# Reordering weight preparation and regrouping the down-projection in a two-layer encoder step

## The chip, the cores and the metric

The kernel runs on one core of one Trainium2 chip. Time is device microseconds of that core for the whole program, both layers included. It is given as the median of several runs; the profile is one profiled execution.

## What is computed

The reference is one step of a two-layer hybrid encoder on 544 frames (512 prompt frames and 32 sample frames), width 1024. Each layer does, in float32:

```python
a_in, a_gate, u, v, q, k, vv, g = split(x @ w_in)
y_a = silu(layer_norm(depthwise_conv31(a_in * sigmoid(a_gate))))
y_b = gelu(u) * spatial_gate(layer_norm(gelu(v)))
y_c = stick_breaking_attention(q, k, vv)
gates = sigmoid(g + b_gate)
merged = gates[0]*(y_a@w_branch[0]) + gates[1]*(y_b@w_branch[1]) + gates[2]*(y_c@w_branch[2])
x = layer_norm(ALPHA * x + merged @ w_out)
f_gate, f_val = split(x @ w_up)                      # 2 x 2816 columns
x = layer_norm(ALPHA * x + (gelu(conv3(f_gate)) * f_val) @ w_down)
```

## The kernel before

**Data.** Everything is held feature-major: 128 features on the partitions, 544 frames along the free side, worked in two halves of 272 (`HALF`, half 0 and half 1). Every large product is made of three matmuls per 128x128 weight tile (`three`, L1454): high weights by high data, high weights by low data, low weights by high data, where "high" is a rounded copy (`fp32r`) and "low" the remainder. So each chunk of weights has to be prepared after its transfer: ScalarE writes the high copy `wh` (`hi()`, L438) and VectorE then the remainder `wl = raw - wh` (`lo()`, L854). TensorE waits for `wl` once per chunk (`arrived()`, L1445).

**Queues.** The order of work on each engine is written out by hand. SyncE issues the chunks in order of use into three slots (`SLOTS = 3`); a chunk's transfer waits until TensorE has finished the chunk three places earlier. `hi()` and `lo()` take no argument: each call handles the next chunk in order of use. Where a call stands in an engine's program therefore decides what it is behind and what is behind it. When a call moves, all that changes is when that next chunk is prepared.

**Stages of a layer.** In order of use the chunks are: six for q, k, v; four for the GLU; four for u and v of the second branch ("uv0" to "uv3" below); then for each of three branches four pairs of a gate chunk (2048 columns, 96 matmuls) and a product chunk (1024 columns, 48 matmuls), with branches in the order B, C, A; four of the output projection; 22 of the up-projection; and four passes over `w_down`. A gate or product chunk is four units, one for each of the accumulator banks 0 to 3.

**The u, v stage.** VectorE runs the depthwise convolution here: four `tensor_scalar` (L1111) and then taps (L1026, four instructions for each tap), in portions `UV_TAPS = (2, 2, 0, 2)` for n = 0 to 3. The chunk that VectorE prepares at L1106 is uv2.

**The third branch (n = 2).** For the pair i, ScalarE turns the four gate banks into sigmoids (`gates`, L653; each also frees its bank). VectorE (`products`, L1176) multiplies them with the four product banks (L1197), adds them into `merged` (L1200), ScalarE makes the high copy of the sum (L677) and VectorE the low one (`low`, L1183 to L1187). Before the change VectorE's order is: product chunk 0's `lo`, the remainder of the convolution branch, the `lo` of gate chunk 1, `products(0)`, then for each further pair two `lo()` (its product chunk, the gate chunk after it) and `products`.

**The down-projection.** Each of the four passes is `down(h)` (L1792): half h, 512 output columns, 22 weight tiles of 512 columns in six groups `KGROUPS = (3, 4, 3, 4, 4, 4)`; a group of k tiles is 12k matmuls. Passes 0 and 1 are half 0, passes 2 and 3 half 1. The layer norm of a finished half runs beside the next passes. Its TensorE parts, `shift()` (L1493) and `moments()` (L1497), are put in by `middle()` after group j = 1 of passes 1, 2 and 3. `shift` leads to `centre` (L902, VectorE: L906, L908), `square_first` (ScalarE, L460) and `squares_open` (VectorE, L912). `moments` leads to `root` (ScalarE, L470 and L472), `variance` (L949), `off_mean` (L954), `inverse` (L958) and `norm` (L963) on VectorE. Between them stand the `hi()` and `lo()` calls for the coming groups (`his(n)`, `los(n)` are n of them).

Of the kernel before, what the change touches and what calls it, by code (L numbers as in the profile page):

```python
# [49 lines left out]
UV_TAPS, B_TAPS, C_FIRST, C_TAPS = (2, 2, 0, 2), 5, 5, 2  # L50
NEVER = -1e20
CONSTS = 14
KGROUPS = (3, 4, 3, 4, 4, 4)
SLOTS = 3

OUT_LAST = 41
# [52 lines left out]
def trunk(nc, adds, x_in, win, wbr, wout, wup, wdn, par_in, bc_in, sguw_in, kc_in, vc_in, gh_in, fh_in,  # L109
          y_out, k_out, v_out, glu_out, ffn_out, sgu_out):  # L110
    with ExitStack() as ctx:
# [321 lines left out]
        def _(act):  # L433
# [4 lines left out]
            def hi():  # L438

                if turn[0] == len(SIZES):  # L440
                    return
                s, n = SLOT[turn[0]], SIZES[turn[0]]
                turn[0] += 1
                act.wait_ge(raw_full[s], c.take(raw_full[s], 16))
                A(wh[s][:, 0:n], raw[s][:, 0:n], ACT.Copy).then_inc(hi_full[s], c.up(hi_full[s]))  # L445
# [129 lines left out]
            for l in range(DEPTH):  # L575
# [55 lines left out]
                for b in range(4):  # L631
                    n = STEPS + b
# [20 lines left out]
                def gates(i, n, after=None):  # L653

                    hi()
                    act.wait_ge(m_sum, c.seen(m_sum))
                    for b in range(4):
                        act.wait_ge(acc_full[b], c.take(acc_full[b]))
                        A(tmp[:, b, :], ps[b][:, 0:HALF], ACT.Sigmoid,  # L659
                                   bias=col(par, PAR["b_gate"] + 8 * BRANCHES[n] + 2 * i + b % 2)).then_inc(  # L660
                                       acc_free[b], c.up(acc_free[b]))
                        if after:
                            after(b)
                        if n == 2 and b == 2:
                            hi()

                def products(i, n):
                    if n < 2:
                        hi()
                    for b in range(4):  # L670
                        c.skip(acc_full[b])
                        c.skip(acc_free[b])
                        if n == 1:
                            c.skip(m_sum)
                        if n == 2:
                            act.wait_ge(m_sum, c.take(m_sum))
                            A(row(mh, 2 * i + b % 2, *((b // 2) * HALF, (b // 2 + 1) * HALF)),  # L677
                                       row(merged, 2 * i + b % 2, *((b // 2) * HALF, (b // 2 + 1) * HALF)),
                                       ACT.Copy).then_inc(m_hi, c.up(m_hi))
# [40 lines left out]
                def skip(bs_):  # L720
                    for b in bs_:
                        c.skip(acc_full[b])
                        c.skip(acc_free[b])
# [66 lines left out]
                def his(n):  # L790
                    for _ in range(n):
                        hi()
# [1 line left out]
                final = l == DEPTH - 1  # L794
                his(5)
                skip(range(4))
                his(3)
                square_first(0)
                his(3)
                square_last(0)  # L800
                his(3)
                root()
                his(2)
                if final:
                    y_even(0)
                    hi()
                else:
                    norm_out(0, "ln2_g", "ln2_b", range(0, 4))
                    hi()
                    norm_out(0, "ln2_g", "ln2_b", range(4, KT))  # L810
                skip(range(4))
                his(3)
                square_first(1)
                his(3)
                square_last(1)
                hi()
            root()
# [4 lines left out]
        def _(dve):  # L822
# [217 lines left out]
            for l in range(DEPTH):  # L1040
# [62 lines left out]
                        lo_second()  # L1103
                    skip((b,))
                attend(STEPS + 4)
                lo()  # L1106
                dve.wait_ge(acc_free[3], c.seen(acc_free[3]))
                dve.wait_ge(vec, c.seen(vec))
                for m in range(CT):
# [6 lines left out]
                for n in range(4):  # L1116
                    if n > 0:
                        skip(range(4))
                    for u in range(UV_TAPS[n]):
                        if n == 3 and u == 1:  # L1120
                            lo()
                        tap(at)
                        at += 1
                    if n == 2:

                        for t in range(5):
                            dve.wait_ge(tok_turned, c.take(tok_turned))
                            r = P if t < 4 else DEC
                            v.tensor_copy(ntok[0:r, t, :], bt[0:r, :]).then_inc(tok_full, c.up(tok_full))
                            dve.wait_ge(tok_full, c.seen(tok_full))  # L1130
                            v.bn_stats(bnst[0:r, t, :], ntok[0:r, t, :]).then_inc(vec, c.up(vec))
                            dve.wait_ge(vec, c.seen(vec))
                            v.bn_aggr(mv[0:r, t, :], bnst[0:r, t, :]).then_inc(vec, c.up(vec))
                            if t == 1:
                                lo()
# [40 lines left out]
                def products(i, n):  # L1176

                    for b in range(4):
                        skip((b,))
                    if n == 0:  # L1180
                        lo_first()

                    def low(b):  # L1183
                        t, cols = 2 * i + b % 2, (b // 2 * HALF, (b // 2 + 1) * HALF)
                        dve.wait_ge(m_hi, c.take(m_hi))
                        v.tensor_tensor(row(ml, t, *cols), row(merged, t, *cols), row(mh, t, *cols).bitcast(F32),
                                        ALU.subtract).then_inc(m_ready[b // 2], c.up(m_ready[b // 2]))  # L1187

                    for b in range(4):
                        t, cols = 2 * i + b % 2, (b // 2 * HALF, (b // 2 + 1) * HALF)  # L1190
                        dve.wait_ge(acc_free[b], c.seen(acc_free[b]))
                        dve.wait_ge(acc_full[b], c.take(acc_full[b]))
                        if n == 0:
                            v.tensor_tensor(row(merged, t, *cols), ps[b][:, 0:HALF], tmp[:, b, :], ALU.mult).then_inc(
                                acc_free[b], c.up(acc_free[b]))
                        else:
                            v.tensor_tensor(tmp[:, b, :], ps[b][:, 0:HALF], tmp[:, b, :], ALU.mult).then_inc(  # L1197
                                acc_free[b], c.up(acc_free[b]))
                            dve.wait_ge(acc_free[b], c.seen(acc_free[b]))
                            done = v.tensor_tensor(row(merged, t, *cols), row(merged, t, *cols), tmp[:, b, :], ALU.add)  # L1200
                            done.then_inc(m_sum, c.up(m_sum))
                        if b == 1 and n < 2:
                            if n == 0:
                                lo_second()
                            else:
                                lo()
                        if n == 2 and b == 1:
                            low(0)
                            low(1)
                    if n == 2:  # L1210
                        low(2)
                        low(3)

                products(0, 0)
                for i in range(3):
# [44 lines left out]
                ln_squares(CT, sqc)  # L1260
                lo()
                conv_lo(1)
                lo()
                products(0, 2)
                for i in range(3):
                    lo()
                    lo()
                    products(i + 1, 2)

# [112 lines left out]
                def los(n):  # L1382
                    for _ in range(n):
                        lo()
# [3 lines left out]
                for b in range(4):  # L1388
                    residual(b, b, 0)
                shift_sum(0)  # L1390
                los(3)
                centre(0)
                lo()
                squares_open()
                los(2)
                last_tiles(0)
                los(3)
                variance()
                for p in range(4):
                    off_mean(0, p)  # L1400
                lo()
                inverse()
                norm(0, 0)
                norm(0, 1)
                lo()
                norm(0, 2)
                norm(0, 3)
                if final:
                    for p in range(4):
                        y_odd(0, p)  # L1410
                    lo()
                else:
                    low_tiles(0, range(0, 4))
                    lo()
                    low_tiles(0, range(4, KT))
                for b in range(4):
                    residual(b, b, 1)
                shift_sum(1)
                los(3)
                centre(1)  # L1420
                lo()
                squares_open()
                los(2)
                last_tiles(1)
                lo()
            variance()
# [11 lines left out]
        def _(pe):  # L1438
# [179 lines left out]
            for r in range(DEPTH):  # L1618
# [173 lines left out]
                def down(h, middle=None):  # L1792
                    at = 0
                    for j, kn in enumerate(KGROUPS):
# [11 lines left out]
                                last.then_inc(acc_full[b], c.up(acc_full[b]))  # L1806
                        read.append(s)
                        at += kn
                        if middle and j == 1:
                            middle()  # L1810


# [80 lines left out]
```

## Time and profile before

| | |
|---|---|
| median of 3 runs | 1905.55 us (1898.85 to 1909.57) |
| the profiled execution | 1909.57 us, span of its instructions 1907.8 us |
| TensorE busy | 1837.0 us, 96% |
| VectorE busy | 1137.9 us, 60% |
| ScalarE busy | 770.1 us, 40% |
| mean granted TensorE clock | 0.983 of full speed |

The span is the time from the first to the last instruction. "Idle before" of a row is the time for which its engine had nothing running just ahead of it, and the arrow names what ended it. A granted clock of 1.00 is 2.4 GHz, 0.50 is 1.2 GHz. Matmuls overlap, so the time for many of them is read from the start of one to the start of a later one.

### The profile page before, as it was taken

How to read it: one execution, taken by the hardware profiler on the slowest of the kernel's cores; microseconds unless marked ns; L12 is line 12 of the kernel's file. 1: busy time of each engine (PE TensorE's matmuls, PEld its weight loads, DVE VectorE, ACT ScalarE, POOL GpSimd, SP SyncE). 2: the span in 40 equal slices, each digit the busy share in tenths (PEclk: the TensorE clock that was granted, in tenths of full speed). 3: DMA queues.
4: the chain of work that ended last, by engine and by line, in shares of the span. 5: the costliest groups of instructions: out<-in, count | busy, mean ns of one | idle time of the engine just before them, and what ended most of it. 6: DMA issues, size and time to landing. Idle time of an engine off the chain costs nothing.

```text
span 1907.8 us, 32749 instructions
## 1 busy us (share of the span) xinstructions
PE 1837.0 (96%) x14392; PEld 1786.0 (94%) x14392; DVE 1137.9 (60%) x1744; ACT 770.1 (40%) x1215; POOL 5.4 (0%) x20
## 2 busy tenths in 40 slices
PE   7999999989999999999999999999899999999997
PEld 7978999989999999999998889899899999999996
DVE  3256689765675444446642657997657754444466
ACT  3355332244355444434533543222534644444342
POOL 0000000000000000000000000000000000000000
PEclk9999999989999999999999999999899999999998
DMA  6311112212213222255533111222222222222543
GB/s 228 109 73 45 59 63 90 71 67 78 89 67 111 89 89 89 83 165 179 171 139 113 45 45 59 81 76 78 67 89 89 79 99 89 89 89 84 182 161 130
DMA packets 36366, 186.00 MB, mean 97 GB/s; under 512 B 7360, under 2 KB 11712, under 8 KB 17920
## 3 DMA queue, kind: packets, MB, share of 16 engines
q1 hardware_dynamic: 34560, 178.34, 27.4%
q10 hardware_dynamic: 1664, 5.57, 0.7%
q8 instruction: 113, 1.85, 0.4%
q14 instruction: 29, 0.24, 0.0%
HBM read 176.75 MB, written 7.15 MB: 96 GB/s over the span
## 4 chain that ended last, share of the span: by engine, by line
PE 77%; DVE 13%; ACT 5%; DMA 3%; issue 2%; ACTq 0%; DVEq 0%
PE acc L1456 23%; PE acc L1461 23%; PE acc L1462 23%; DVE acc L1026 6%; DVE wl L861 2%; DMA v_out<-vfm 1%; PE small L1577 1%; PE turned L1556 1%; PE score L1527 1%; ACT wh L445 1%; ACT xT L479 1%; ACT xh L480 1%; DMA xT<-x_in 1%; DMA raw<-win 1%; PE score L1529 1%
## 5 line engine op out<-in xcount | busy, mean ns | idle before, releaser
L1456 PE MATMUL acc<-xh,wh 128*128 128x272 f32 x2944 | 866.1, 294 | 22.9 <-DVE xl L828 8.3
L1461 PE MATMUL acc<-xl,wh 128*128 128x272 f32 x2944 | 854.9, 290 | 0.0
L1462 PE MATMUL acc<-xh,wl 128*128 128x272 f32 x2944 | 854.3, 290 | 0.0
L1456 PEld LDWEIGHTS acc<-xh,wh 128*128 128x128 f32 x2944 | 562.9, 191 | 28.4 <-DVE wl L861 10.2
L1461 PEld LDWEIGHTS acc<-xl,wh 128*128 128x128 f32 x2944 | 562.2, 191 | 0.3
L1462 PEld LDWEIGHTS acc<-xh,wl 128*128 128x128 f32 x2944 | 560.6, 190 | 0.0
L861 DVE TENSOR_TENSOR wl<-raw,wh 128x2048 fp32r<-128x2048 f32 (+2 forms) x157 | 325.2, 2071 | 244.9 <-ACT wh L445 244.8
L445 ACT ACTIVATE wh<-raw 128x2048 fp32r<-128x2048 f32 (+2 forms) x175 | 306.8, 1753 | 166.8 <-DMA raw<-wdn 114.5
L1456 PE MATMUL acc<-fhh,wh 128*128 128x272 f32 x704 | 204.7, 291 | 3.0 <-DVE xT L1274 1.8
L1462 PE MATMUL acc<-fhh,wl 128*128 128x272 f32 x704 | 202.6, 288 | 0.0
L1461 PE MATMUL acc<-fll,wh 128*128 128x272 f32 x704 | 202.4, 287 | 0.0
L1026 DVE SCALAR_TENSOR_TENSOR acc<-glu,par,acc 128x574 f32<-128x574 f32 x240 | 176.9, 806 | 0.1
L1328 DVE SCALAR_TENSOR_TENSOR cbuf<-gex,par,cbuf 128x546 f32<-128x546 f32 x44 | 34.5, 785 | 197.9 <-ACT cbuf L756 197.9
L1456 PEld LDWEIGHTS acc<-fhh,wh 128*128 128x128 f32 x704 | 132.5, 188 | 4.3 <-issue 2.0
L659 ACT ACTIVATE tmp<-acc,par 128x272 f32<-128x272 f32 x96 | 46.8, 487 | 222.4 <-PE acc L1462 222.3
L1461 PEld LDWEIGHTS acc<-fll,wh 128*128 128x128 f32 x704 | 132.4, 188 | 0.2
L1462 PEld LDWEIGHTS acc<-fhh,wl 128*128 128x128 f32 x704 | 132.3, 188 | 0.0
L985 DVE TENSOR_TENSOR_SCAN keep<-keep,zero 128x128 f32<-128x128 f32 (+4 forms) x68 | 57.7, 848 | 65.5 <-ACT beta L498 58.4
L1456 PE MATMUL acc<-mh,wh 128*128 128x272 f32 x256 | 74.9, 293 | 0.0
L1461 PE MATMUL acc<-ml,wh 128*128 128x272 f32 x256 | 73.8, 288 | 0.0
L1462 PE MATMUL acc<-mh,wl 128*128 128x272 f32 x256 | 73.5, 287 | 0.0
L765 ACT ACTIVATE fhh<-tmp 128x272 fp32r<-128x272 f32 x88 | 35.2, 430 | 81.9 <-DVE tmp L1356 42.2
(215 smaller groups left out, 2193.2 us busy)
## 6 DMA issues: line engine op xcount, KB each, us to landing
raw<-win SPq DMA_DIRECT2D x51, 1024.0 KB, 5.0
raw<-wup SPq DMA_DIRECT2D x44, 1024.0 KB, 4.9
raw<-wdn SPq DMA_DIRECT2D x32, 1024.0 KB, 4.9
raw<-wbr SPq DMA_DIRECT2D x24, 512.0 KB, 3.6
raw<-wdn SPq DMA_DIRECT2D x16, 768.0 KB, 4.2
raw<-wout SPq DMA_DIRECT2D x8, 1024.0 KB, 5.0
k_out<-k ACTq DMA_DIRECT2D x2, 1088.0 KB, 9.4
v_out<-vfm ACTq DMA_DIRECT2D x2, 1088.0 KB, 11.6
```

Source lines behind the costliest of these rows:

```text
L445: A(wh[s][:, 0:n], raw[s][:, 0:n], ACT.Copy).then_inc(hi_full[s], c.up(hi_full[s]))
L479: A(xT[:, t, dcol(h)], sq[:, t, :], ACT.Identity, scale=g_, bias=b_)
L480: A(xh[:, t, dcol(h)], sq[:, t, :], ACT.Identity, scale=g_, bias=b_).then_inc(lx_hi, c.up(lx_hi))
L659: A(tmp[:, b, :], ps[b][:, 0:HALF], ACT.Sigmoid, bias=col(par, PAR["b_gate"] + 8 * BRANCHES[n] + 2 * i + b % 2)).then_inc(acc_free[b], c.u ...
L765: A(row(fhh[b // 2], 2 * i + b % 2, 0, HALF), tmp[:, b, :], ACT.Copy).then_inc(f_hi, c.up(f_hi))
L861: v.tensor_tensor(wl[s][:, 0:n], raw[s][:, 0:n], wh[s][:, 0:n].bitcast(F32), ALU.subtract).then_inc(lo_full[s], c.up(lo_full[s]))
L985: v.tensor_tensor_scan(keep[b][:, T - w:T][:, ::-1], keep[b][:, T - w:T][:, ::-1], zero[:, 0:1].broadcast_to([P, w]), 1.0, ALU.mult, ALU.a ...
L1026: v.scalar_tensor_tensor(out=acc[:, m, :], in0=glu_at(m, j), scalar=col(par, PAR["conv_w"] + j * CT + m), in1=acc[:, m, :], op0=ALU.mult, ...
L1328: v.scalar_tensor_tensor(out=cbuf[:, m, :], in0=gex[:, m, 1:GEX - 1], scalar=col(par, PAR["fw"] + FT + t), in1=cbuf[:, m, :], op0=ALU.mult ...
L1456: first = mm(out, a, xs[0], start=start, stop=False)
L1461: mm(out, a, xs[1], start=False, stop=False)
L1462: return mm(out, b, xs[0], start=False, stop=stop)
```

## The change

It does four things. In the u, v stage VectorE's `lo()` at L1106 goes away and one is put after the third tap. In the third branch ScalarE's second `hi()` of each pair moves behind the fourth sigmoid, and VectorE's `lo()` for each next gate chunk (after the last pair: for the first chunk of the output projection) moves from ahead of `products` to its end. The groups of the down-projection become `(4, 2, 4, 4, 4, 4)`, and `middle()` follows group 0. Around it the `hi()` and `lo()` calls are redistributed, and two of the four `off_mean` of half 0 move behind the first two `norm`.

```diff
-KGROUPS = (3, 4, 3, 4, 4, 4)
+KGROUPS = (4, 2, 4, 4, 4, 4)
...
@@ ScalarE @@
                 def gates(i, n, after=None):
...
                         if after:
                             after(b)
-                        if n == 2 and b == 2:
-                            hi()
 
                 def products(i, n):
-                    if n < 2:
-                        hi()
+                    hi()
...
                 his(5)
                 skip(range(4))
-                his(3)
+                hi()
                 square_first(0)
-                his(3)
+                his(5)
                 square_last(0)
-                his(3)
+                hi()
                 root()
-                his(2)
+                hi()
                 if final:
                     y_even(0)
                     hi()
...
                     norm_out(0, "ln2_g", "ln2_b", range(4, KT))
+                his(3)
                 skip(range(4))
-                his(3)
+                hi()
                 square_first(1)
-                his(3)
+                his(5)
                 square_last(1)
                 hi()
@@ VectorE @@
                 attend(STEPS + 4)
-                lo()
...
                     for u in range(UV_TAPS[n]):
-                        if n == 3 and u == 1:
+                        if n and u == 1:
                             lo()
                         tap(at)
...
                     if n == 2:
                         low(2)
                         low(3)
+                        lo()
...
                 conv_lo(1)
-                lo()
                 products(0, 2)
                 for i in range(3):
-                    lo()
                     lo()
                     products(i + 1, 2)
...
                 shift_sum(0)
-                los(3)
+                lo()
                 centre(0)
                 lo()
                 squares_open()
-                los(2)
+                los(4)
                 last_tiles(0)
-                los(3)
+                lo()
                 variance()
-                for p in range(4):
-                    off_mean(0, p)
-                lo()
+                off_mean(0, 0)
+                off_mean(0, 1)
                 inverse()
                 norm(0, 0)
                 norm(0, 1)
                 lo()
+                off_mean(0, 2)
+                off_mean(0, 3)
                 norm(0, 2)
                 norm(0, 3)
...
                     low_tiles(0, range(4, KT))
+                los(3)
                 for b in range(4):
                     residual(b, b, 1)
                 shift_sum(1)
-                los(3)
+                lo()
                 centre(1)
                 lo()
                 squares_open()
-                los(2)
+                los(4)
                 last_tiles(1)
                 lo()
@@ TensorE @@
-                        if middle and j == 1:
+                        if middle and j == 0:
                             middle()
```

## Rows read from the trace of the kernel before

**Rows 1.** The page: busy time and share of the span, TensorE.

```profile
PE 1837.0 (96%) x14392; PEld 1786.0 (94%) x14392; DVE 1137.9 (60%) x1744; ACT 770.1 (40%) x1215; POOL 5.4 (0%) x20
```

**Rows 2.** TensorE's waits over the span: us, times, longest.

```profile
PE acc L1456 <- DVE wl L861: 6.9, 10, 1.9
```

**Rows 3.** Timeline, third branch, pair 1: start, duration, instruction, idle before.

```profile
452.03 2.29 DVE L861 TENSOR_TENSOR wl<-raw,wh 128x2048 fp32r<-128x2048 f32 x1 [5.25 <-ACT wh L445]
...
452.71 0.49 ACT L659 ACTIVATE tmp<-acc,par 128x272 f32<-128x272 f32 x1 [0.71 <-PE acc L1462]
...
458.55 0.29 PE L1456 MATMUL acc<-xh,wh 128*128 128x272 f32 x1
...
459.66 1.02 DVE L1186 TENSOR_TENSOR ml<-merged,mh 128x272 fp32r<-128x272 f32 x2
```

**Rows 4.** Timeline of TensorE, third branch, pair 0 and the start of gate chunk 1.

```profile
435.78 0.39 PE L1456 MATMUL acc<-yah,wh 128*128 128x272 f32 x1 [1.56 <-ACT tmp L659]
...
440.35 0.36 PE L1456 MATMUL acc<-xh,wh 128*128 128x272 f32 x1 [0.62 <-DVE tmp L1197]
```

**Rows 5.** Timeline, u, v stage: VectorE around L1106, TensorE's first matmul of uv2.

```profile
206.81 2.28 DVE L861 TENSOR_TENSOR wl<-raw,wh 128x2048 fp32r<-128x2048 f32 x1
209.01 2.04 DVE L1111 TENSOR_SCALAR acc<-glu,par 128x574 f32<-128x574 f32 x4
211.09 11.73 DVE L1026 SCALAR_TENSOR_TENSOR acc<-glu,par,acc 128x574 f32<-128x574 f32 x16
...
216.84 0.29 PE L1456 MATMUL acc<-xh,wh 128*128 128x272 f32 x1
```

**Rows 6.** Timeline, pass 1 of the down-projection from `shift` on.

```profile
855.72 0.62 PE L1495 MATMUL small<-st,mean_c 128*128 128x272 f32 x2
855.98 0.49 PE L1456 MATMUL acc<-fhh,wh 128*128 128x272 f32 x1
...
858.86 1.28 DVE L906 SCALAR_TENSOR_TENSOR xT<-xT,small 128x1088 f32<-128x1088 f32 x1
...
861.37 1.11 ACT L460 ACTIVATE tmp<-xT 128x1088 f32<-128x1088 f32 x1 [4.75 <-DVE xT L908]
862.39 1.90 ACT L445 ACTIVATE wh<-raw 128x2048 fp32r<-128x2048 f32 x1
...
864.32 2.29 DVE L861 TENSOR_TENSOR wl<-raw,wh 128x2048 fp32r<-128x2048 f32 x1 [2.99 <-ACT wh L445]
```

**Rows 7.** Timeline, pass 2 of the down-projection from `moments` on.

```profile
890.17 0.62 PE L1499 MATMUL small<-st,mean_d 128*128 128x272 f32 x2
...
890.88 0.49 PE L1456 MATMUL acc<-fhh,wh 128*128 128x272 f32 x1
...
891.48 1.28 ACT L472 ACT_TABLE_LOAD   x1
893.89 0.53 ACT L472 ACTIVATE st<-st,eps 128x272 f32<-128x272 f32 x1 [1.13 <-DVE st L949]
...
901.13 1.85 DVE L958 RECIPROCAL st<-st 128x272 f32<-128x272 f32 x1
903.01 1.36 DVE L963 TENSOR_TENSOR sq<-xT,st 128x544 f32<-128x544 f32 x2
```

**Rows 8.** TensorE's waits in passes 2 and 3, first layer.

```profile
884.06 0.39 PE L1456 MATMUL acc<-fhh,wh 128*128 128x272 f32 x1 [0.61 <-DVE wl L861]
...
915.59 0.36 PE L1456 MATMUL acc<-fhh,wh 128*128 128x272 f32 x1 [1.79 <-DVE xT L1274]
```

**Rows 9.** Windows: us, busy of PE, PEld, DVE, ACT, POOL, granted clock, DMA share, GB/s.

```profile
350.04:363.69 13.65, 13.65 (x96) 13.65 (x97) 8.49 (x13) 1.46 (x3) 0.00 (x0) 0.87 0.23 77
370.14:382.28 12.14, 12.14 (x96) 12.14 (x97) 8.49 (x13) 1.46 (x3) 0.00 (x0) 1.00 0.24 88
915.59:920.18 4.59, 4.59 (x37) 4.59 (x37) 4.27 (x6) 0.84 (x1) 0.00 (x0) 1.00 0.56 175
996.20:1003.10 6.90, 5.91 (x27) 5.92 (x28) 1.62 (x3) 0.00 (x0) 0.00 (x0) 0.51 0.01 2
```

## The prediction

> **What bounds the kernel now.** I read the page first: TensorE is busy for 96% of the span [rows 1], so a change can win at most its waits, and every new wait of TensorE is paid in full unless something later gives it back. Next the list of TensorE's waits: it waits for prepared weights (`wl`) only for 6.9 us in all [rows 2]. So nearly all chunks are now ready in time, and the question for each moved `hi()` or `lo()` is by how much it was early. That is read from timelines of the three stages that the change touches. I laid the end of each chunk's `lo` beside the start of TensorE's first matmul on it, before and after the move.
>
> Two durations recur. A `lo` of 2048 columns takes 2.29 us [rows 3]. TensorE takes 12.1 us for 96 matmuls at full clock, so 24 matmuls are 3.0 us and 48 are 6.0 [rows 9].
>
> **Third branch, VectorE.** Before, the `lo` of gate chunk i+1 stands ahead of `products(i)`: for gate chunk 2 it runs at 452.03 and TensorE needs it at 458.55 [rows 3], 4.2 us after its end. After the change it stands behind `products(i)`, and that ends only after TensorE's last unit of product chunk i has been multiplied, added, copied by ScalarE and lowered. The trace shows that tail: TensorE is through with the product chunk at 458.55, the last lowering ends at 459.66 + 1.02 = 460.68 [rows 3], 2.13 later. Then comes the `lo`, 2.29. TensorE has nothing to do meanwhile, since the very next matmul needs this chunk: 2.13 + 2.29 = a wait of 4.4 us. It happens for gate chunks 2 and 3 and for the first output chunk: 3 x 4.4 = 13.2.
>
> For gate chunk 1 something is given back. ScalarE's `hi` no longer stands ahead of the fourth sigmoid, so the last two units of product chunk 0 run on from 435.78 for 3.0 us, to 438.8 [rows 4]. Adding 4.4 gives 443.2, against 440.35 before [rows 4]: 2.9 us. Sum 16.1 a layer, 32.2 for both.
>
> **Third branch, ScalarE.** The moved `hi` now follows the fourth sigmoid, which ends at 452.71 + 0.49 = 453.2 [rows 3]. With 1.9 for the `hi` [rows 6] it is done at 455.1, ahead of the tail above. It costs nothing as long as the late `lo` covers it; were the `lo` still early, it would end at 457.4, still 1.1 before 458.55.
>
> **u, v stage.** uv2's `lo` ends at 209.1 now and is needed at 216.84 [rows 5]. It moves behind four L1111 (2.08 from start to start) and three taps, twelve L1026 at 11.73 / 16 = 0.73 us, 8.8 together [rows 5]. So it starts at 206.81 + 2.1 + 8.8 = 217.7 and ends at 220.0. TensorE waits 3.1 us, 6.2 for both layers. VectorE does the same work by the fourth tap, but the token statistics that follow are released by TensorE's transposes, which are then late too. I take nothing back.
>
> **Down-projection.** The total of tiles stays 22, so TensorE's own work does not change. What changes is the cover. The next preparation behind `shift` is a chain: two VectorE instructions, the squares, a `hi`, a `lo`, from 858.86 to 864.32 + 2.29 = 866.61, 7.75 us [rows 6]. Before, `centre` waited behind two more `lo`, for groups 2 and 3, and TensorE had those two groups (7 tiles) to work on. Now only one `hi` and `lo` (group 1) are ahead of it, and `his(5)` stands behind the squares, so group 2 itself ends the chain. `shift` ends 0.62 after its start; with 0.03 to the next engine the chain ends at 0.65 + 7.75 = 8.4. TensorE has group 1 alone, two tiles: 0.26 + 3.0 = 3.3. Wait: 5.1 us, in passes 1 and 3.
>
> In pass 2 the same with `moments`, counted from 890.17 [rows 7]. The table load for the root begins at 1.31 and takes 1.28, the root 0.53, the reciprocal 1.85, two `norm` 1.36: 6.4 with the small steps between. `variance` and the first two `off_mean` lie beside the table load. The `lo` of group 2 stands behind: 8.7. TensorE goes on at 0.71 with two tiles, to 3.7 [rows 7]. Wait: 5.0.
>
> Back come the waits at 884.06 and 915.59, 0.6 and 1.8 [rows 8]: `moments` comes a group earlier, VectorE has its norms done before pass 2 ends and reaches the residuals in time. The first of them recurs in the second layer, the second does not. So 15.2 a layer, 30.4, less 3.0: 27.4.
>
> Queues past which things move: SyncE's order is untouched. Each transfer waits for the group three back, so waits of TensorE only loosen it. Group 2 of pass 0, behind a shorter group, may come a few tenths late; I leave this in the range.
>
> **Sum of the waits.** 32.2 + 6.2 + 27.4 = 65.8 us, in 16 new waits of 2.9 to 5.1 us (eight, two and six).
>
> **The clock.** After a wait of 1.88 us ahead of 350.04 TensorE took 13.65 us for 96 matmuls at a granted clock of 0.87, against 12.14 at 1.00 [rows 9]: the wait was followed by a stretch at 1.2 GHz that cost 1.5. A longer wait shows a longer stretch: 6.90 us at 0.51, of which TensorE was busy 5.91 [rows 9], 3.0 lost. The wait of 1.79 ahead of 915.59 [rows 8] drew none: 1.00 behind it [rows 9]. For the new waits, all longer than these two short ones, I bound the price by 0 and 3.0 and take 2.2, between the two rows: 16 x 2.2 = 35. The Trainium skill, "TensorE: Matmul & The Clock Gate", Part 1, states that the throttled state is the default and that idle gaps bring it back. By that rule the sum has this term, and without it the time is that of the first rival; the window rows agree with the rule.
>
> **Total.** 65.8 + 35 = 101 on the profiled execution's own 1909.6 gives 2010.4. That execution is 4 us above the median of the runs, so for a median I say 2008.
>
> **Rivals.**
>
> *The clock hardly falls.* Then the waits alone are paid: 1905.6 + 66 = 1971, and with a third of the falls 1983. For it speaks the 1.79 us wait without a cost; against it that all new waits are longer. 0.08.
>
> *Late transfers on top.* Every wait releases slots later, and short group 1 leaves group 3 only 3.0 + 6.0 us for transfer, `hi` and `lo`. If each new wait drew another of 1 us and the clock cost 3.0 each, it would be 1905.6 + 66 + 16 + 48 = 2036. Against it: the new waits themselves give the transfers more time than they lose. 0.08.
>
> *Part of the waits is hidden.* If VectorE could begin the late `lo` while an instruction ahead of it waits, the third branch would cost nothing: 2008 - 32 - 18 = 1958. The idle 2.99 us ahead of the `lo` at 864.32, with the square sum behind it ready since 861.37 + 1.11, speaks against it [rows 6]: the engine held its order. The same page of the Trainium skill lists ScalarE and VectorE as strict first-in first-out. 0.03.
>
> *Faster.* The change frees `products` from standing behind a `lo` that waits for ScalarE (5.25 us idle at 452.03 [rows 3]). If this and the earlier moments were all that reached TensorE, it would win 440.35 - 438.8 = 1.5 at pair 0 of each layer, and the 3.0 below: 1905.6 - 6 = 1900. It decides at the end of TensorE's product chunk: the `lo` would have to end by then, so the tail of 2.13 + 2.29 us would have to fit ahead of the unit that it depends on. I see no way for it. 0.01.
>
> *No effect*, the moved calls being covered after all: 1905, 0.01.
>
> **How the numbers follow.** The main case, waits as counted and a clock term between 1.5 and 3.0 each, holds 0.79 and spans 1905.6 + 66 + 24 = 1995 to 1905.6 + 66 + 48 = 2020. A tenth either way in the waits widens it to 1988 and 2027. Reaching to the first and second rival gives 1983 to 2030. A change of 0.5% (9.5 us) is about what a measurement of this kernel can tell from none: faster 0.01, same 0.02, slower 0.97.
>
> **What would show it.** TensorE's waits for `wl L861` grow from 6.9 us to some 77, with waits of about 4.4 us at the start of gate chunks 2 and 3 and of the output projection, 5 us at group 2 of passes 1, 2 and 3, and 3.1 us at uv2. Behind most of them stands a stretch at half clock, and the mean granted clock falls to about 0.97. The waits at 884 and 915 are gone. I would be wrong if the first matmul of those chunks showed no idle time, or if the granted clock stayed at 1.00 behind them.

## The result and the profile after

| | before | after |
|---|---|---|
| median | 1902.22 us (4 runs) | 2001.61 us (4 runs) |
| profiled execution | 1909.57 us | 1999.12 us |
| span | 1907.8 us | 1997.4 us |
| TensorE busy | 1837.0 us | 1858.7 us |
| mean granted clock | 0.983 | 0.970 |

The changed kernel is slower: ratio 1.0512, 95% interval 1.0471 to 1.0554, 97 us on 1902. The medians differ by 99 us, the two profiled executions by 89.6 (that of before was its slowest run, that of after lies below its median). TensorE's busy time grew by 21.7 us, so the rest of the 89.6, 67.9 us, is idle time. That is the split to explain: 67.9 of waits, 21.7 of slower matmuls. It is the split of these two executions. The kernel before ran 43 times beside the experiments, with a mean granted clock of 0.983 to 0.990 (median 0.986), so its profiled execution, at 0.983, had more time at half clock than most. The changed kernel's five executions had 0.965 to 0.970, the profiled one 0.970. So 21.7 is less than a usual pair of executions would show.

The list of TensorE's waits in the changed kernel (us in total, times, longest) shows where the idle time is. One row answers to [rows 2] and has grown from 6.9 to 77.9 us. Most line numbers are one to three lower than before, and L659 is now L660.

```profile
PE acc L1455 <- DVE wl L860: 77.9, 26, 4.8
```

The third branch of the first layer, timeline of TensorE (start, duration, instruction, idle before): the last product units of pair 0, then the first matmuls of gate chunks 1, 2 and 3 and of the first output chunk.

```profile
433.79 0.39 PE L1455 MATMUL acc<-yah,wh 128*128 128x272 f32 x1 [1.56 <-ACT tmp L660]
...
441.90 0.39 PE L1455 MATMUL acc<-xh,wh 128*128 128x272 f32 x1 [4.82 <-DVE wl L860]
...
466.02 0.56 PE L1455 MATMUL acc<-xh,wh 128*128 128x272 f32 x1 [4.22 <-DVE wl L860]
...
490.11 0.59 PE L1455 MATMUL acc<-xh,wh 128*128 128x272 f32 x1 [4.22 <-DVE wl L860]
...
514.16 0.59 PE L1455 MATMUL acc<-mh,wh 128*128 128x272 f32 x1 [4.22 <-DVE wl L860]
```

And the tail ahead of the second of these, ScalarE and VectorE. It answers to [rows 3]: the last copy, the last `low`, and at once the `lo` that TensorE waits for (merged here with the next one).

```profile
462.86 0.43 ACT L675 ACTIVATE mh<-merged 128x272 fp32r<-128x272 f32 x1 [0.84 <-DVE merged L1198]
...
463.32 0.44 DVE L1184 TENSOR_TENSOR ml<-merged,mh 128x272 fp32r<-128x272 f32 x1
463.68 3.42 DVE L860 TENSOR_TENSOR wl<-raw,wh 128x2048 fp32r<-128x2048 f32 x2
```

In the u, v stage the `lo` of uv2 has moved from 206.81 [rows 5] to 215.76, behind three taps, and TensorE waits for it:

```profile
215.76 2.29 DVE L860 TENSOR_TENSOR wl<-raw,wh 128x2048 fp32r<-128x2048 f32 x1
...
218.11 0.39 PE L1455 MATMUL acc<-xh,wh 128*128 128x272 f32 x1 [2.98 <-DVE wl L860]
```

In pass 1 of the down-projection the chain of [rows 6] is there again, link for link, but now TensorE has nothing prepared when it is half through:

```profile
873.33 1.29 DVE L905 SCALAR_TENSOR_TENSOR xT<-xT,small 128x1088 f32<-128x1088 f32 x1 [3.56 <-PE small L1494]
...
875.85 1.11 ACT L460 ACTIVATE tmp<-xT 128x1088 f32<-128x1088 f32 x1 [10.19 <-DVE xT L907]
...
878.80 2.29 DVE L860 TENSOR_TENSOR wl<-raw,wh 128x2048 fp32r<-128x2048 f32 x1 [2.98 <-ACT wh L445]
...
881.14 0.60 PE L1455 MATMUL acc<-fhh,wh 128*128 128x272 f32 x1 [4.85 <-DVE wl L860]
```

Pass 2, behind `moments`, answers to [rows 7]:

```profile
913.40 0.62 PE L1498 MATMUL small<-st,mean_d 128*128 128x272 f32 x2
...
914.47 1.28 ACT L472 ACT_TABLE_LOAD   x1
...
916.32 1.85 DVE L957 RECIPROCAL st<-st 128x272 f32<-128x272 f32 x1
...
918.21 1.36 DVE L962 TENSOR_TENSOR sq<-xT,st 128x544 f32<-128x544 f32 x2
...
919.48 2.29 DVE L860 TENSOR_TENSOR wl<-raw,wh 128x2048 fp32r<-128x2048 f32 x1
...
921.83 0.59 PE L1455 MATMUL acc<-fhh,wh 128*128 128x272 f32 x1 [4.34 <-DVE wl L860]
```

Pass 3 has the same 4.85 as pass 1. The waits of [rows 8] are gone in the first layer, and so is the one that the second layer had at the place of the 0.61.

The slower matmuls are read from windows that begin with the first matmul after a wait (us, busy of PE, PEld, DVE, ACT, POOL, granted clock, DMA share, GB/s). They answer to [rows 9]. The first is uv2 with its transposes, the second and third are 96 matmuls of a gate chunk (gate chunk 1 of the second branch, behind a wait of 1.90 us, and gate chunk 2 of the third), the last two 48 of a group.

```profile
218.11:231.58 13.47, 13.47 (x108) 13.47 (x109) 9.64 (x14) 2.38 (x4) 0.00 (x0) 1.00 0.22 79
350.29:362.40 12.11, 12.11 (x96) 12.11 (x97) 8.48 (x13) 1.46 (x3) 0.00 (x0) 1.00 0.25 87
466.02:479.69 13.67, 13.67 (x96) 13.67 (x97) 1.08 (x1) 1.46 (x3) 0.00 (x0) 0.88 0.23 78
881.14:889.39 8.25, 8.25 (x49) 8.25 (x49) 3.99 (x4) 1.92 (x1) 0.00 (x0) 0.71 0.38 127
921.83:930.20 8.37, 8.37 (x49) 8.37 (x49) 7.58 (x13) 8.37 (x13) 0.00 (x0) 0.70 0.36 125
```

At full clock 96 matmuls take 12.1 and 48 take 6.0. So a wait of 4.2 us is followed by 1.6 us lost, one of 4.3 to 4.9 in the down-projection by 2.3 to 2.4, and the 2.98 us at uv2 by nothing.

### The profile page after: what moved, and what is told of

It reads as the page before. It is cut to its first block, busy times and chain, and to the rows that moved or that the text cites. A ratio compares the mean times of both kernels' runs of the same rounds, so it can differ in the third digit from the quotient of the medians.

```text
span 1997.4 us, 32749 instructions
## 1 busy us (share of the span) xinstructions
PE 1858.7 (93%) x14392; PEld 1806.3 (90%) x14392; DVE 1137.2 (57%) x1744; ACT 769.8 (39%) x1215; POOL 5.4 (0%) x20
## 4 chain that ended last, share of the span: by engine, by line
PE 74%; DVE 16%; ACT 5%; DMA 3%; issue 2%; ACTq 0%; DVEq 0%
PE acc L1455 22%; PE acc L1460 22%; PE acc L1461 22%; DVE acc L1025 7%; DVE wl L860 4%; ACT wh L445 1%; DMA v_out<-vfm 1%; PE small L1576 1%; PE score L1526 1%; PE turned L1555 1%; DMA raw<-win 1%; DMA xT<-x_in 1%; DVE tmp L1195 1%; PE score L1528 1%; DVE merged L1192 1%
## 5 line engine op out<-in xcount | busy, mean ns | idle before, releaser
L860 DVE TENSOR_TENSOR wl<-raw,wh 128x2048 fp32r<-128x2048 f32 (+1 forms) x157 | 324.3, 2071 | 208.9 <-ACT wh L445 208.8
L445 ACT ACTIVATE wh<-raw 128x2048 fp32r<-128x2048 f32 (+1 forms) x175 | 306.2, 1752 | 184.2 <-DMA raw<-wdn 124.9
L1455 PE MATMUL acc<-fhh,wh 128*128 128x272 f32 x704 | 211.9, 301 | 28.7 <-DVE wl L860 28.7
L1460 PE MATMUL acc<-fll,wh 128*128 128x272 f32 x704 | 208.7, 297 | 0.0
L1461 PE MATMUL acc<-fhh,wl 128*128 128x272 f32 x704 | 207.9, 295 | 0.0
L1455 PEld LDWEIGHTS acc<-fhh,wh 128*128 128x128 f32 x704 | 138.9, 197 | 30.6 <-DVE wl L860 30.4
L660 ACT ACTIVATE tmp<-acc,par 128x272 f32<-128x272 f32 x96 | 46.6, 488 | 272.9 <-PE acc L1461 272.8
L1460 PEld LDWEIGHTS acc<-fll,wh 128*128 128x128 f32 x704 | 138.9, 197 | 0.2
L1461 PEld LDWEIGHTS acc<-fhh,wl 128*128 128x128 f32 x704 | 138.6, 197 | 0.0
L1195 DVE TENSOR_TENSOR tmp<-acc,tmp 128x272 f32<-128x272 f32 x64 | 28.0, 438 | 116.1 <-PE acc L1461 116.1
```

The lines of the kernel that those rows point to most:

```text
L660: A(tmp[:, b, :], ps[b][:, 0:HALF], ACT.Sigmoid, bias=col(par, PAR["b_gate"] + 8 * BRANCHES[n] + 2 * i + b % 2)).then_inc(acc_free[b], c.u ...
L860: v.tensor_tensor(wl[s][:, 0:n], raw[s][:, 0:n], wh[s][:, 0:n].bitcast(F32), ALU.subtract).then_inc(lo_full[s], c.up(lo_full[s]))
L1455: first = mm(out, a, xs[0], start=start, stop=False)
L1460: mm(out, a, xs[1], start=False, stop=False)
L1461: return mm(out, b, xs[0], start=False, stop=stop)
```

## The experiments

Ratios are to the kernel before, run on the same chip beside them, with 95% intervals. Each kernel is the one before with the edit shown. The first four experiments share their runs of the kernel before, and so do e5 to e8 and the last two.

### e1_branch: the third-branch part alone

```diff
-                        if n == 2 and b == 2:
-                            hi()
...
                 def products(i, n):
-                    if n < 2:
-                        hi()
+                    hi()
...
                         low(3)
+                        lo()
...
-                lo()
                 products(0, 2)
                 for i in range(3):
-                    lo()
                     lo()
```

> The kernel before with the third-branch part of the change alone (the lo behind products, the hi behind the fourth sigmoid). My theory: waits of 4.4 us ahead of gate chunks 2 and 3 and the first output chunk, net 2.9 at gate chunk 1, 32 us for both layers, and a stretch at half clock behind each, 1.6 us apiece as the changed kernel's trace has them (13.6 us for 96 matmuls against 12.0), 13 us: 45 us slower than before, ratio 1.024. Rival, the clock costs nothing: 32 us, 1.017. Rival, the down-projection carries the loss: under 10 us, below 1.005.

Measured: 1952.76 us, ratio 1.0240 (1.0216 to 1.0264), 46 us against the 45 expected. The list of waits has the preparation at:

```profile
PE acc L1452 <- DVE wl L858: 42.9, 19, 4.8
```

and the 96 matmuls of gate chunk 3, behind a wait of 4.2 us, take 13.56 us:

```profile
494.14:507.70 13.56, 13.56 (x96) 13.56 (x97) 1.08 (x1) 1.46 (x3) 0.00 (x0) 0.87 0.22 79
```

This part carries nearly half of the loss, and both rivals (32 us; under 10 us) are out.

### e2_branch_busy: the same waits, with TensorE kept at work

```diff
+                def busy():
+                    for _ in range(28):
+                        mm(bs[0][:, 0:HALF], identr[:, :], xh[:, 0, 0:HALF], start=True, stop=True)
...
                 for r in range(3):
+                    busy()
                     chunk()
                     chunk(xs=ya, nk=CT)
+                busy()
```

(on top of e1_branch)

> As e1_branch, with 28 matmuls of 272 columns on data that is there anyway (3.5 us at full clock, into an accumulator bank that nobody reads) ahead of each of the eight late chunks, so that TensorE works while it would wait. The outputs stay the same. If the time behind each wait is the clock's fall after idle time, the granted clock stays at 1.00 there and this kernel is faster than e1_branch by about 8 x 1.6 = 13 us, although it does 224 matmuls more. If the slow matmuls behind a wait come from something else (operands contended by VectorE and the transfers), it is as slow as e1_branch or slower.

Measured: 1939.87 us, ratio 1.0165 (1.0140 to 1.0191), 12.9 us faster than e1_branch in the medians, with 224 more matmuls. The idle time ahead of gate chunk 2 is 0.72 us instead of 4.22, although the chunk comes no sooner, and its 96 matmuls run at full clock:

```profile
465.04 0.39 PE L1452 MATMUL acc<-xh,wh 128*128 128x272 f32 x1 [0.72 <-DVE wl L858]
```

```profile
465.04:477.10 12.06, 12.06 (x96) 12.06 (x97) 1.08 (x1) 1.46 (x3) 0.00 (x0) 1.00 0.25 88
```

VectorE's and ScalarE's work beside these 96 matmuls is the same as in e1_branch (1.08 and 1.46 us), so contention does not make the matmuls behind a wait slow; the granted clock after idle time does. This is the second term of the sum, shown apart from the first: 8 x 1.6 = 13.

### e3_lo_mid: the `lo` in the middle of `products`

```diff
                         if n == 2 and b == 1:
                             low(0)
                             low(1)
+                            lo()
                     if n == 2:
                         low(2)
                         low(3)
-                        lo()
```

(on top of e1_branch)

> As e1_branch, but the lo stands in the middle of products, behind the first two low(), instead of at its end. In the rows of before the second low() ends at 457.64; with 2.29 for the lo it ends at 459.9 against TensorE's need at 458.55: a wait of 1.4 us, too short for the clock to fall. Theory: three waits of 1.4 and under 1 at gate chunk 1 in each layer, 10 us slower than before, ratio 1.005. If it is moving the lo away from ahead of products at all that costs (through the order of the preparations, not through the tail), it is about as slow as e1_branch.

Measured: 1917.89 us, ratio 1.0063 (1.0039 to 1.0088), 12 us against the 10 expected. Timeline of TensorE at gate chunk 2:

```profile
455.68 0.40 PE L1452 MATMUL acc<-xh,wh 128*128 128x272 f32 x1 [1.19 <-DVE wl L858]
```

The wait is 1.19 at gate chunks 2 and 3 and the first output chunk. At gate chunk 1 it is 2.25, where I had expected under 1. Why it is longer there was not followed up. The same call, two banks earlier, costs a quarter: what costs is the tail of the last two banks ahead of it.

### e4_hi_alone: ScalarE's part of it alone

```diff
-                        if n == 2 and b == 2:
-                            hi()
...
-                    if n < 2:
-                        hi()
+                    hi()
```

> The kernel before with ScalarE's hi behind the fourth sigmoid alone; VectorE's order stays. The hi ends at 455.1, the lo follows at once and ends at 457.4, 1.1 us ahead of TensorE's need, so I expect no wait: within 2 us of before, ratio 1.000. But VectorE now stands in that lo until 457.4 with products behind it, so the first two product banks come free later and the tail ends later; if TensorE needs those banks first, it waits about 1 us for each of six gate chunks and the ratio is 1.003 or more.

Measured: 1910.99 us, ratio 1.0025 (1.0013 to 1.0036), 4.8 us. This lies between the two expectations, and my own (no wait) was wrong. TensorE has a new or longer wait of this kind at two places in each layer, gate chunk 1 and the second output chunk:

```profile
437.69 0.36 PE L1453 MATMUL acc<-xh,wh 128*128 128x272 f32 x1 [1.66 <-DVE tmp L1194]
...
499.70 0.39 PE L1453 MATMUL acc<-mh,wh 128*128 128x272 f32 x1 [1.51 <-DVE wl L858]
```

The first is the rival: VectorE stands in the `lo` that comes late, and a product bank that TensorE needs is freed late. The waits there were 0.62 before [rows 4] and 0.40 at the last product unit, so it adds 0.6. The second I had not looked for. The `hi` of the first output chunk is later, so its `lo` and the `products` behind it end later, and with them ScalarE's copies, behind which the `hi` of the second output chunk stands. 2 x (0.6 + 1.5) = 4.3 us. There is no wait ahead of gate chunks 2 and 3.

### e5_uv: the u, v part alone

```diff
                 attend(STEPS + 4)
-                lo()
...
-                        if n == 3 and u == 1:
+                        if n and u == 1:
                             lo()
```

> The kernel before with the u, v part alone: the lo of uv2 behind four first instructions and three taps of the convolution. Theory: one wait of 3.1 us in each layer, 6 us, and no fall of the clock to speak of (the changed kernel's trace shows 13.4 us for uv2 with its transposes, as before): ratio 1.003. Rival, VectorE gives it back because its taps start 2.3 us earlier: 1.000. Rival, each wait draws a long fall: 12 us, 1.006.

Measured: 1914.46 us, ratio 1.0042 (1.0025 to 1.0058), 8 us; the interval holds the 6 us of my theory and neither the first rival's 0 nor, narrowly, the second's 12. The 2 us above the theory are not explained. Behind the wait of 2.95 us the clock stays up, which speaks against the second rival too:

```profile
219.70:233.17 13.47, 13.47 (x108) 13.47 (x109) 9.65 (x14) 3.11 (x4) 0.00 (x0) 1.00 0.24 80
```

### e6_down, e7_down_cover3, e8_down_cover0: the down-projection's part, with three covers

e6_down is this part of the change alone. e7_down_cover3 leaves `KGROUPS` at (3, 4, 3, 4, 4, 4), so that 4 tiles stand behind `shift` and `moments`. e8_down_cover0 leaves `middle()` behind group 1:

```diff
-KGROUPS = (3, 4, 3, 4, 4, 4)
+KGROUPS = (4, 2, 4, 4, 4, 4)        # not in e7_down_cover3
...
-                        if middle and j == 1:
+                        if middle and j == 0:        # not in e8_down_cover0
                             middle()
```

> The kernel before with the down-projection's part alone: groups (4, 2, 4, 4, 4, 4), middle behind group 0, the hi and lo calls and off_mean as changed. Theory: waits of 5.1, 5.0 and 5.1 us in each layer less 3.0 won, 27 us, and 2.3 us of half clock behind each of the six, 14 us: 41 us slower, ratio 1.022. Rival, clock free: 27 us, 1.014. Rival, the third branch carries the loss: below 1.005.

> As e6_down, but the groups stay (3, 4, 3, 4, 4, 4), so that the group behind shift and moments has 4 tiles (6.0 us) instead of 2 (3.0 us). If the wait is a chain of about 8.4 us less the cover of one group, it falls by 3.0 us to about 2 us in each of the six places; these are at the edge of what drew a fall of the clock (1.9 us did, 1.8 did not), and the chains are the same: 6 x 2.1 - 3 = 10 us and up to 6 x 1.5 of clock, 10 to 19 us slower, ratio 1.005 to 1.010. If the order of the calls alone costs, whatever the sizes: 1.022 as e6_down.

> As e6_down, but middle stays behind group 1, so that no group at all that is prepared stands between shift or moments and the group whose preparation ends the chain. By the same sum the wait is 8.4 - 0.3 = 8.1 us in passes 1 and 3 and 8.0 in pass 2, 3 us more than in e6_down in each of six places: 18 us slower than e6_down, ratio to before about 1.031. If the wait is set by something else than the cover (the transfers, say), it is as e6_down, 1.022.

| | ratio | us | prepared work behind `shift` | wait in pass 1 |
|---|---|---|---|---|
| e6_down | 1.0189 (1.0163 to 1.0215) | +36 | 2 tiles, 3.0 us | 4.85 |
| e7_down_cover3 | 1.0036 (1.0023 to 1.0049) | +7 | 4 tiles, 6.0 us | 0.86 |
| e8_down_cover0 | 1.0312 (1.0289 to 1.0335) | +59 | none | 7.84 |

The waits are from these rows, one kernel each:

```profile
855.57 0.59 PE L1459 MATMUL acc<-fhh,wh 128*128 128x272 f32 x1 [4.85 <-DVE wl L862]
```

```profile
852.36 0.39 PE L1459 MATMUL acc<-fhh,wh 128*128 128x272 f32 x1 [0.86 <-DVE wl L862]
```

```profile
863.40 0.60 PE L1459 MATMUL acc<-fhh,wh 128*128 128x272 f32 x1 [7.84 <-DVE wl L862]
```

e6_down lost 36 us where 41 were expected, more than the 27 of a free clock and far more than its other rival. e8_down_cover0 came out at its expected ratio, but it stands 24 us behind e6_down and not 18. Its waits for `wl` grew by what was expected, from 37.4 to 56.1 us in all, and the matmuls took 4.4 us longer (1849.4 against 1845.0 us busy); the rest of the 24 is not explained.

From no cover to two tiles the wait falls by 2.99 us, which is 24 matmuls. From two to four it falls by 3.99: 3.0 for the cover, and the group at the end of the chain has 3 tiles instead of 4 there, so its `hi` and `lo` are 0.4 and 0.5 shorter. That is where I had said 2.1 and 0.9 was measured. With waits under 1 us no clock is lost at these places, but a wait of 1.5 us (2.7 in the second layer) appears one group later in pass 2; the total of 7 us is less than the 10 to 19 expected.

### e9_taps and e10_taps_residual: the reading turned to use

```diff
-UV_TAPS, B_TAPS, C_FIRST, C_TAPS = (2, 2, 0, 2), 5, 5, 2
+UV_TAPS, B_TAPS, C_FIRST, C_TAPS = (2, 2, 0, 2), 4, 4, 4
```

and in e10_taps_residual also

```diff
                     lo()
+                    residual(0, 0, 1)
+                    residual(1, 1, 1)
                     low_tiles(0, range(4, KT))
-                for b in range(4):
+                for b in range(2 if not final else 0, 4):
                     residual(b, b, 1)
```

> Not a part of the change, but the same reading turned to use: the kernel before with the 30 convolution taps spread otherwise (B_TAPS, C_FIRST, C_TAPS from 5, 5, 2 to 4, 4, 4). TensorE waits in each layer for lo about 1.2, 1.0, 1.0 and 1.9 us at gate chunks 2 and 3 of the first branch and 0 and 1 of the second, where VectorE has five taps (14.6 us) beside 18.1 us of matmuls, while the second branch's pairs have only two. Moving one tap (2.9 us) out of each of the first places ends those waits and the half-clock stretch behind the last: 5.1 + 1.5 us; the pairs with four taps then hold 18.7 us of VectorE work against 18.1 and cost up to 1.2 back. Theory: 5 us a layer, 10 us faster, ratio 0.995. Rival, the load only moves: the second branch's pairs become the new wait and nothing is won, 1.000.

> As e9_taps, and in the first layer the residuals of banks 0 and 1 stand ahead of the last four low tiles, so that pass 3 need not wait for VectorE (1.8 us at 915.59 in the trace of before). Theory: another 1.8 us, ratio 0.994, which these rounds can hardly tell from e9_taps; the profile should show that wait gone. Rival: the wait moves to bank 2 or 3 and stays.

Measured: e9_taps 1893.77 us, ratio 0.9935 (0.9913 to 0.9956); e10_taps_residual 1892.14 us, ratio 0.9930 (0.9915 to 0.9946). Both beat both kernels. In e9_taps the waits of 1.2, 1.0 and 1.0 us are no longer in the list at all, and in place of the 1.88 at gate chunk 1 of the second branch there is 0.25:

```profile
344.45 0.39 PE L1456 MATMUL acc<-xh,wh 128*128 128x272 f32 x1 [0.25 <-DVE wl L861]
```

The 1.2 us that I had charged for the fuller pairs did not come: those wait 0.25, as before. The row of L861 still has 6.3 us (6.9 before), because the wait at gate chunk 0 of the third branch is 1.3 and 2.2 us in the two layers, where it was 0.5. That wait differs between executions: it is 0.5 where TensorE ran the matmuls just ahead of it at half clock and so came later. In e10_taps_residual the wait at the start of pass 3 in the first layer is gone. Its 1.6 us against e9_taps are less than these runs can tell from nothing.

## Why the prediction held, step by step

**What bounds the kernel.** Confirmed: each new wait was paid in full, 67.9 us of idle time more against 65.8 summed. The 16 new waits are 69.0 us, and 5 us are given back (0.62 and 0.40 at the end of pair 0 in each layer, and the waits of [rows 8]). The other 4 are small changes at old waits. The largest is at gate chunk 0 of the third branch, 1.2 and 2.2 us instead of 0.5 twice, which was not in the sum.

**Third branch, VectorE.** The forecast was 4.4 us; the waits are 4.22. At gate chunk 1 the forecast was net of what is given back, 2.9. The wait itself is 4.82, and from the last two product units to the gate chunk it now takes 441.90 - 433.79 = 8.1 us, where it took 440.35 - 435.78 = 4.6 [rows 4]: 3.5 more. e3_lo_mid shows that the tail is the cause.

**Third branch, ScalarE.** Inside the whole change this step costs nothing that can be seen, since the late `lo` covers it. The step's second half missed something: with an early `lo` the gate chunk is still prepared in time, 1.1 us ahead by the forecast, and e4_hi_alone shows no wait ahead of gate chunks 2 and 3. But the moved `hi` by itself costs 4.8 us. I had followed the `hi` to its own chunk and not what stood behind the `lo`.

**u, v stage.** 3.1 predicted, 2.98 measured.

**Down-projection.** 5.1, 5.0, 5.1 predicted; 4.85, 4.34, 4.85 measured, and the gain of 3.0 came. Of the 0.66 us that the 4.34 is short, the chain has 0.27: it ends 921.83 - 913.40 = 8.43 behind the start of `moments` instead of 8.7, since the table load begins 914.47 - 913.40 = 1.07 behind it, where [rows 7] had 1.31. The other 0.4 is cover: idle time counts from the end of the last matmul, 921.83 - 4.34 = 917.49, which is 4.1 behind `moments` and not 3.7. The few tenths by which group 2 of pass 0 might come late are one wait of 0.40 us, in the second layer. That the wait is the chain less the cover is shown by three covers (e6 to e8).

**The clock.** The mechanism is shown by e2_branch_busy. The size was too large: I took 2.2 us for each of 16 waits, 35 us. The trace has 12.8 us behind the eight of the third branch (1.6 each on average), 14.3 behind the six of the down-projection (2.3 to 2.5 each) and none behind two: 27. TensorE's busy time grew by less, 21.7. Part of the difference is that stretches at half clock which before has behind waits of 1.9 us are missing in this execution of after (1.00 at 350.29, against 0.87 in [rows 9]). The Trainium skill's rule ("TensorE: Matmul & The Clock Gate", Part 1), that idle gaps bring the throttled state back, agrees with the 14 waits of 4.2 us and more: a stretch at half clock follows each of them. The medians are another pair: they differ by 99.4 us, and if the waits are 67.9 us there too, 31 are left for the clock. This is an estimate, as only two executions were profiled; the lower clock of the other executions of after, and the higher one of most executions of before, speak for it.

**The sum.** The terms make 100.8 us, and the medians differ by 99.4. That they agree so closely is in part luck: against the 89.6 us between the two profiled executions the sum is 11 us too large, and within the clock term the 2.2 us were too much at ten waits, two of which cost nothing, and slightly too little at six. The step from 2010.4 to 2008 is a slip: less 4 us for the slow profiled execution it is 2006.4. So of the 6.4 us between 2008 and 2001.6, the slip is 1.6, the kernel before with its fourth run (1902.2 instead of 1905.6) is 3.4, and the terms are 1.4.

**The rivals.** The clock hardly falling (1971) is ruled out by e1 and e2, late transfers on top (2036) by the times, a hidden third branch (1958) by e1, and a faster kernel or no effect (1900, 1905) by the times again. The parts add up: 2.40 + 0.42 + 1.89 = 4.7% against 5.1% for the whole, at the lower edge of its interval (4.7 to 5.5).

## What to carry to other kernels

When preparation calls are placed by hand in in-order queues, lay for each chunk the end of its preparation beside the first instruction that needs it; a call may move back by that slack and no further. What decides is the whole chain ahead of the call, up to the last unit of the consumer's own previous work, less the prepared work that the consumer has left. Follow also what stands behind the moved call on its engine: its own chunk can be in time and a later one late. Where an engine at 96% must wait a few microseconds, count the half-clock stretch behind the wait too; and look for places where the load of the preparing engine can be spread, as with the taps.

## What the runs showed of the hardware

The granted clock does not follow from the length of one wait alone. All 14 waits of 4.2 us or more in the changed kernel were followed by a stretch at 1.2 GHz, costing 1.4 to 2.5 us. Both of 2.98 us were followed by none. One of 1.88 us was followed by a stretch in the profiled execution of before, and the same wait of 1.90 us in the changed kernel was not. The twelve profiled executions together, without their first and last 50 us, say the same. At 118 waits of 0.9 to 1.7 us no stretch at 1.2 GHz began during the wait or within 3 us behind it; at all 55 waits of more than 3.1 us one did. In between both occur: at the wait of 1.9 us at gate chunk 1 of the second branch in 6 of 20 cases, at a wait of 3.04 us late in that branch in 13 of 24, at the 2.95 and 2.98 us of uv2 in none of 4. What decides there stays open. Twenty-eight matmuls without use, put into each of the eight waits of 4.2 to 4.8 us of the third branch, kept the clock at 1.00 behind them and won 1.6 us for each place.
